# Gate and up projections of four feed-forward stages by Strassen's product, with two of four weight sums made by accumulating DMA transfers

## The edit

For 20 of the 22 hidden blocks the products with two gate blocks (then with two up blocks, each as a left and a right half of four row blocks) become one Strassen product over a 2x2 split of the operands. One side of the split is even and odd blocks of `h`, the other is the first and second 256 tokens. Seven half-products stand for the eight. Each is one unit of eight weight blocks against 256 tokens, 24 matmuls. Sums of `h` are made once per stage (`combine_dve`). The sums of weights are made per pair: `a22+a21` and `a21+a11` by a transfer that accumulates into the buffer (`add_weights`, GpSimd's queue), and two more by VectorE in the same buffer, one after the other (`sum_2_dve`, `sum_4_dve`). Five plain and two accumulating transfers feed a pair. Partial products are copied out of PSUM by ScalarE and added by VectorE. The modulation vectors are laid out anew: one during the gate and up units and five during the down units of the first two stages, four during the down units of the third. The hardware loops of these stages become straight code.

The diff, cut to its core (`z, b, w` are the buffers `xr`; blank lines are left out):

```diff
+            x, y = (raw_slots[(cur.r + k) % RAW] for k in range(2))
+            z, b, w = pair_slots
+            for j in range(PAIRS):
+                own[L, j] = u = cur.u
+                for r in range(7):
+                    prod.plan(("u", u + r))
+                cur.u += 7
+                summed.plan(*[(L, j, k) for k in (2, 4)])
+                cur.added += 16
+                snap.plan(*[(L, j, k) for k in ("p1", "p5", "u2", "u3")])
+                joined.plan(*[(L, j, k) for k in ("g1", "v2", "g2", "m2", "m1")])
+                value.plan((L, j, 1), (L, j, 2))
+                d = cur.d
+                plan_pair_load(L, j, "a11", x, d, u, (summed.sem, summed.at((L, j, 2))))
+                plan_pair_load(L, j, "a12", y, d + 1, u + 3, (summed.sem, summed.at((L, j, 4))))
+                plan_pair_load(L, j, "a21", z, d + 2, None, (lo_ready, u + 5))
+                plan_pair_load(L, j, "a22", b, d + 3, None, (lo_ready, u + 6))
+                plan_pair_load(L, j, "last", w, d + 3, u + 6, (lo_ready, u + 7))
+                for k, r in ((2, 2), (4, 5)):
+                    source[u + r] = (b.tile, summed.sem, summed.at((L, j, k)))
+                for k, r, slot in ((0, 1, b), (1, 4, z)):
+                    source[u + r] = (slot.tile, added[k], cur.added)
+                negated.add(u + 2)
+                cur.d += 4
...
+        ADA_GATE = {"ffn0": 2, "ffn1": 8}
+        ADA_DOWN = {"ffn0": range(3, 8), "ffn1": range(9, 14), "ffn2": range(14, 18), "ffn3": ()}
...
+        def pair_pe(pe, L, j):
+            u = own[L, j]
+            of_a, of_b, of_c = pair_banks(j)
+            def product(r, b, moving, first):
+                pe.wait_ge(lo_ready, u + r + 1)
+                for half in range(2):
+                    mm = three_passes(pe, psum[:, b, HALF * half:HALF * half + HALF],
+                                      unit_blocks(u + r, range(4 * half, 4 * half + 4)), moving,
+                                      first=(first and half == 0), skip=True)
+                prod.give(mm, ("u", u + r))
+            def bank_free(name):
+                if j >= 2:
+                    pe.wait_ge(joined.sem, joined.at((L, j - 2, name)))
+                elif j == 1:
+                    pe.wait_ge(evac.sem, evac.at(("g", own[L, "g"] + 3)))
+            bank_free("m1")
+            product(0, of_b, moving_h(0, 0), True)
+            bank_free("g2")
+            if j == 0:
+                pe.wait_ge(combined_lo.sem, combined_lo.at((L, U)))
+            product(1, of_c, moving_t(U), True)
+            pe.wait_ge(snap.sem, snap.at((L, j, "p1")))
+            if j == 0:
+                pe.wait_ge(combined_lo.sem, combined_lo.at((L, T2)))
+            product(2, of_b, moving_t(T2), False)
+            bank_free("g1")
+            product(3, of_a, moving_h(1, 0), True)
+            pe.wait_ge(snap.sem, snap.at((L, j, "u2")))
+            product(4, of_b, moving_t(T3), False)
+            product(5, of_c, moving_h(1, 1), False)
+            pe.wait_ge(snap.sem, snap.at((L, j, "u3")))
+            if j == 0:
+                pe.wait_ge(combined_lo.sem, combined_lo.at((L, T4)))
+            product(6, of_b, moving_t(T4), False)
...
-            b = 4
-            for times, j in segments:
-                with pe.Fori(0, times) as i:
-                    for k in range(8):
-                        pe.wait_ge(lo_ready, i * 8 + (u0 + b + k + 1))
-                        pe.wait_ge(evac.sem, i * 8 + (g0 + b + k - 4 + 1))
-                        three_passes(pe, bank(g0 + k), unit_blocks(u0 + k, range(NC)),
-                                     chunks_of(h_hi, h_lo, range(NC))).then_inc(prod.sem, 1)
...
+            for j in range(PAIRS):
+                pair_pe(pe, L, j)
...
+        def sum_2_dve(dve, L, j):
+            if j < PAIRS:
+                loaded(dve, L, j, "a11")
+                summed.give(dve.tensor_tensor(xr[:, 1], xr[:, 1], home[L, j, "a11"][0].tile, ALU.add), (L, j, 2))
+        def sum_4_dve(dve, L, j):
+            loaded(dve, L, j, "a12")
+            summed.give(dve.tensor_tensor(xr[:, 1], xr[:, 1], home[L, j, "a12"][0].tile, ALU.add), (L, j, 4))
...
+        def pair_dve(dve, L, j):
+            u, final = own[L, j], j == PAIRS - 1
+            split_lo(dve, u + 3)
+            if j:
+                products_dve(dve, L, j - 1)
+            split_lo(dve, u + 4)
+            sum_4_dve(dve, L, j)
+            if final:
+                a_lo_dve(dve, L, 0)
+            split_lo(dve, u + 5)
+            if j < NC and L in ADA_GATE:
+                ada_rows(dve, ADA_GATE[L], ada_acc, [j])
+            if final:
+                if L in ADA_GATE:
+                    ada_close_dve(dve, ADA_GATE[L])
+                a_lo_dve(dve, L, 1)
+            split_lo(dve, u + 6)
+            if final:
+                a_lo_dve(dve, L, 2)
+            gate_sum_dve(dve, L, j, 0)
+            split_lo(dve, u + 7)
+            if final:
+                a_lo_dve(dve, L, 3)
+            split_lo(dve, u + 8)
+            sum_2_dve(dve, L, j + 1)
+            up_sum_dve(dve, L, j)
+            if final:
+                a_lo_dve(dve, L, 4)
+            gate_sum_dve(dve, L, j, 1)
+            split_lo(dve, u + 9)
+            if final:
+                a_lo_dve(dve, L, 5)
...
+        def combine_dve(dve, L):
+            even, odd = (h_full[:, side:NC:2] for side in range(2))
+            first, second = slice(0, HALF), slice(HALF, S)
+            dve.wait_ge(full.sem, full.at((L, NC - 1)))
+            combined.give(dve.tensor_tensor(t_sum[:, U], even[:, :, first], even[:, :, second], ALU.subtract), (L, U))
+            combined.give(dve.tensor_tensor(t_sum[:, T3], odd[:, :, second], even[:, :, second], ALU.subtract), (L, T3))
+            dve.wait_ge(combined.sem, combined.at((L, U)))
+            combined.give(dve.tensor_tensor(t_sum[:, T2], t_sum[:, U], odd[:, :, second], ALU.add), (L, T2))
+            dve.wait_ge(combined.sem, combined.at((L, T2)))
+            combined.give(dve.tensor_tensor(t_sum[:, T4], t_sum[:, T2], odd[:, :, first], ALU.subtract), (L, T4))
+            for x in (U, T3, T2, T4):
+                dve.wait_ge(combined_hi.sem, combined_hi.at((L, x)))
+                combined_lo.give(dve.tensor_tensor(t_lo[:, x], t_sum[:, x], t_hi[:, x].bitcast(F32), ALU.subtract),
+                                 (L, x))
...
+            products_dve(dve, L, PAIRS - 1)
+            a_lo_dve(dve, L, 6)
+            a_lo_dve(dve, L, 7)
+            for k in range(24):
+                i, ks = k // 4, (2 * (k % 4), 2 * (k % 4) + 1)
+                if k:
+                    split_lo(dve, u1 + k + LEAD)
+                if k < 3:
+                    a_lo_dve(dve, L, 8 + k)
+                if k >= 7 and k % 4 == 3 and k // 4 <= len(mods):
+                    ada_close_dve(dve, mods[k // 4 - 1])
+                if i < len(mods):
+                    ada_rows(dve, mods[i], (ada_acc, ada_odd)[i % 2], ks)
+                if k == 21:
+                    next_columns(dve, own_order, L)
+                if k % 3 == 2:
+                    post_chunk_dve(dve, own_order, L, k // 3, g1, y_ffn)
...
+        def add_weights(pool, L, j):
+            if j == PAIRS:
+                return
+            for name, other, k in (("a22", "a21", 0), ("a21", "a11", 1)):
+                slot = home[L, j, name][0]
+                pool.wait_ge(*own[L, j, name])
+                pool.dma_start(slot.tile, stream[home[L, j, other][2]], accum_op=ALU.add).then_inc(added[k], 16)
+        def ada_piece(pool, t):
+            pool.wait_ge(ada_used, t - 1 - NC)
+            pool.dma_start(ada_raw[:, t % 2], ada[t]).then_inc(ada_loaded[t % 2], 16)
+        def ffn_pool(pool, L):
+            add_weights(pool, L, 0)
+            for j in range(PAIRS):
+                add_weights(pool, L, j + 1)
+                if j < NC and L in ADA_GATE:
+                    ada_piece(pool, ADA_GATE[L] * NC + 2 + j)
+            if ADA_DOWN[L]:
+                for t in range(ADA_DOWN[L][0] * NC + 2, min((ADA_DOWN[L][-1] + 1) * NC + 2, 18 * NC)):
+                    ada_piece(pool, t)
+        def ffn_sp(sp, L):
+            u = own[L, "u"]
+            for m in range(4):
+                fetch(sp, u + m)
+            for j in range(PAIRS):
+                fetch(sp, (L, j, "a11"))
+                fetch(sp, (L, j, "a12"))
+                if L == "ffn3" and j == 0:
+                    sp.wait_ge(prod.sem, prod.at(("u", u - 1)))
+                fetch(sp, (L, j, "a21"))
+                fetch(sp, (L, j, "a22"))
+                fetch(sp, (L, j, "last"))
+            for k in range(24):
+                fetch(sp, own[L, "down"] + k)
```

More of the change, by code:

```diff
@@ L179, in kernel_program, with y_ffn, a_two, a_two_lo @@
         ada_acc = at("ada_acc", [P, D])
+        ada_odd = nc.alloc_sbuf_tensor_at("ada_odd", [P, D], F32, offset=ta_base)
         shift_acc = nc.alloc_sbuf_tensor_at("shift_acc", [P, D], F32, offset=ta_base)
         BY_PE = 2
-        top[0] = region
```

(182 more changed lines are left out.)

364 lines of the change are left out of this document (208 added, 156 removed).

## The computation

```python
D_MODEL = 1024; SEQ = 512; D_FF = 11 * D_MODEL // 4; N_MOD = 9

def swiglu(h, w_in, w_out):
    gate, up = jnp.split(h @ w_in, 2, axis=-1)
    return (jax.nn.silu(gate) * up) @ w_out

def modulated_sublayer(x, mod, g_pre, g_post, fn, weight):
    shift, scale, gate = mod[:, 0], mod[:, 1], mod[:, 2]
    h = rmsnorm(x, g_pre) * (1.0 + scale) + shift
    y = rmsnorm(fn(h), g_post)
    return x + weight * (1.0 + gate) * y
...
    sc = jax.nn.silu(c)
    for i in range(DEPTH):
        mod = (sc @ ada_w[i] + ada_b[i]).reshape(B, N_MOD, D_MODEL)[:, :, None, :]
        x = modulated_sublayer(x, mod[:, 0:3], g[0], g[1],
                               lambda h: swiglu(h, ffn_w_in[i, 0], ffn_w_out[i, 0]), 0.5)
```

## The kernel as it stood

| | before |
|---|---|
| time, median of 3 runs (lowest to highest) | 3120.8 us (3117.79 to 3121.87) |
| span of the profiled execution | 3119.5 us |
| TensorE busy | 2998.4 us (96%), 14714 matmuls |
| VectorE busy | 1690.3 us (54%) |
| ScalarE busy | 1169.4 us (37%) |
| GpSimd busy | 624.8 us (20%) |
| chain that ended last, by engine | TensorE 58%, issue 24%, VectorE 8%, GpSimd 6%, DMA 3% |
| high part of one unit (`w_hi`, ScalarE) | 1048 ns each, x256 |
| issue of one `ada_raw` transfer on GpSimd | 528 ns each, x126 |
| `ada_raw`, 512 KB, from issue to landing | 4.7 us median, x128 |

### One profiled run, no edit

One profiled execution on the slowest core, in us unless ns is written; L12 is line 12 of the kernel. 1 busy time (PEld: TensorE's weight loads), 2 busy tenths in 40 slices (PEclk: granted clock), 3 DMA queues, 4 the chain that ended last, 5 costly groups with the idle time before them and its releaser, 6 DMA issues.

```text
span 3119.5 us, 40915 instructions
## 1 busy us (share of the span) xinstructions
PE 2998.4 (96%) x14714; PEld 2485.1 (80%) x14714; DVE 1690.3 (54%) x2741; ACT 1169.4 (37%) x2047; POOL 624.8 (20%) x369
## 2 busy tenths in 40 slices
PE   7999989999999999979999999999999999999999
PEld 7888878888888888757788888787788777877887
DVE  5545567554565334689531113378477533966763
ACT  3223233222232222466432222364444324544442
POOL 1100002010000000100334443313322233042223
PEclk9999999999999999999999999999999999999999
DMA  5655531555535233210222232302211222032113
GB/s 213 197 180 168 173 109 55 189 192 167 172 115 175 95 101 104 66 28 14 68 81 94 95 107 88 122 28 75 95 48 48 87 99 91 19 107 65 48 48 108
DMA packets 88668, 322.52 MB, mean 103 GB/s; under 512 B 10320, under 2 KB 11088, under 8 KB 87888
## 3 DMA queue, kind: packets, MB, share of 16 engines
q1 hardware_dynamic: 65024, 233.65, 23.1%
q0 software_dynamic: 19520, 71.31, 6.7%
q10 hardware_dynamic: 3984, 15.64, 1.5%
HBM read 312.18 MB, written 6.29 MB: 102 GB/s over the span
## 4 chain that ended last, share of the span: by engine, by line
PE 58%; issue 24%; DVE 8%; POOL 6%; DMA 3%; ACT 2%; ACTq 0%; POOLq 0%; SPq 0%; DVEq 0%
PE psum L379 47%; POOL w_lo L360 6%; PE psum L2190 3%; PE psum L1093 2%; PE psum L436 1%; DMA ada_raw<-ada_in 1%; PE psum L1060 1%; DMA raw<-stream_in 1%; PE psum L447 1%; PE psum L743 1%; DVE pt_lo L1158 1%; DVE tb L498 1%; DVE small L1139 1%; DVE h_lo L507 1%; DVE ta L647 1%
## 5 line engine op out<-in xcount | busy, mean ns | idle before, releaser
L360 POOL TENSOR_TENSOR w_lo<-raw,w_hi 128x1024 fp32r<-128x1024 f32 x221 | 536.2, 2434 | 1605.2 <-ACT w_hi L334 1423.4
L379 PE MATMUL psum<-h_hi,w_hi 128*128 128x512 f32 x1824 | 499.8, 400 | 27.8 <-DVE h_lo L507 9.5
L379 PE MATMUL psum<-h_hi,w_lo 128*128 128x512 f32 x1824 | 488.2, 394 | 0.0
L379 PE MATMUL psum<-h_lo,w_hi 128*128 128x512 f32 x1824 | 486.1, 392 | 0.0
L379 PEld LDWEIGHTS psum<-h_hi,w_hi 128*128 128x128 f32 x1824 | 345.0, 190 | 116.6 <-DVE h_lo L507 15.7
L379 PEld LDWEIGHTS psum<-h_hi,w_lo 128*128 128x128 f32 x1824 | 345.8, 190 | 75.2
L379 PEld LDWEIGHTS psum<-h_lo,w_hi 128*128 128x128 f32 x1824 | 343.7, 188 | 75.5
L348 ACT ACTIVATE w_hi<-raw 128x1024 fp32r<-128x1024 f32 x256 | 258.1, 1048 | 162.2 <-DMA raw<-stream_in 161.9
L354 DVE TENSOR_TENSOR w_lo<-raw,w_hi 128x1024 fp32r<-128x1024 f32 x192 | 228.0, 1221 | 110.7 <-ACT w_hi L348 104.4
L334 ACT ACTIVATE w_hi<-raw 128x1024 fp32r<-128x1024 f32 x177 | 185.5, 1052 | 207.1 <-PE psum L379 108.4
L869 ACT ACTIVATE a_hi<-tb 128x512 f32 (+1 forms) x88 | 55.6, 632 | 547.8 <-DVE tb L914 547.8
(11 more groups left out here) (460 smaller groups left out, 4806.0 us busy)
## 6 DMA issues: line engine op xcount, KB each, us to landing
raw<-stream_in SPq DMA_DIRECT2D x433, 512.0 KB, 3.7
ada_raw<-ada_in POOLq DMA_DIRECT2D x128, 512.0 KB, 4.7
ada_first<-ada_in POOLq DMA_DIRECT2D x4, 1024.0 KB, 17.3
ada_first<-ada_in SPq DMA_DIRECT2D x4, 1024.0 KB, 22.2
x_held<-X ACTq DMA_DIRECT2D x2, 2048.0 KB, 6.8
X<-x_held ACTq DMA_DIRECT2D x2, 2048.0 KB, 8.4
X<-xT_in ACTq DMA_DIRECT2D x1, 2048.0 KB, 9.5
out_x<-X SPq DMA_DIRECT2D x8, 256.0 KB, 2.5
```

The costliest lines, as they stand in the source:

```text
L360: pool.tensor_tensor(w_lo[:, u % RING], raw[:, u % RAW], w_hi[:, u % RING].bitcast(F32), ALU.subtract).then_inc(lo_ready, 1)
L379: mm = pe.matmul(dst, w[wi], m[mi], start=(first and n == 0), stop=(last and n == total - 1), skip_group_check=skip)
```

## Timing with the edit

The edit cost 5.3% of the run time.

The changed kernel takes 3287.93 us (median of 4 runs, 3281.21 to 3294.65), against 3121.34 us before (3117.79 to 3123.96). The ratio is 1.0532, with a 95% interval of 1.051 to 1.0553: 167 us slower. The profiled execution spans 3292.9 us, 173.4 us more than before.

The account below looks back on a forecast made before the run. It took one buffer's round per pair to bound the gate and up units, and `ada_raw` buffer turns the down units: 3120.8 + 55 + 70 + 8 (sums of `h`), about 3250 us, range 3120 to 3340 us.

Parts of the forecast that it names:

- The gain of the product: Gate and up units: 168 matmuls of 256 columns take at least 20 us per pair against 22.04, at best 77 us less.
- The round of the buffer: Gate and up units: one buffer goes round once per pair, 22 us, or 24 us if accumulating or sharing costs 1 to 2.
- the 50 to 60 us: Gate and up stages: the loss predicted over 40 pairs from one buffer's round; 55 us stands in the sum.
- 8 us for the sums of `h`: Start of four stages: making the sums of `h` costs about 2 us each, 8 us in the sum.
- the forecast's own links: One buffer's round per pair: load 3.7 us, accumulating load at least 4.7, split 2.3, VectorE up to the release 11.
- The strongest way to the other side: Buffer's round overlaps TensorE's lead, pairs run at 20 us, only about 50 us of down waits appear: 3095 us.
- the turn of the `ada_w` buffers: Down units: two `ada_raw` pieces per unit, 6.6 us against TensorE's 5.05, about 88 us over 20, 20 and 16 units.
- 18 us of such waits before: Down units: some 18 us of waits for buffer turns were there before the change, so only 70 us is added.
- a turn of 6.6 us: Down units, one `ada_raw` buffer: 4.70 us of transfer, about 0.6 us to issue, 1.29 us of work.
- the 5.05 us beside it: Down units: TensorE's time per unit, 66 matmuls in three units, set against the buffer's turn.

## Looking back

### Why the prediction was right

**The cause.** The change is slower because two waits for transfers replace TensorE as the limit of the feed-forward stages. In the gate and up units one buffer goes through a plain load, an accumulating load, a split and two sums for each of the 40 pairs (Strassen products), 24.1 us in the mean for a pair whose matmuls need 20.0 us and which took 22.04 us before. With a second such buffer in one stage alone (its load issued earlier there), and nothing left out, that stage's gate and up part fell from 264.6 to 227.5 us and the kernel from 3287.9 to 3246.0 us. In the down units two buffers of modulation weights are refilled once per unit, and a unit takes 7.0 to 7.2 us; without these transfers (the multiply-adds stay) it takes 5.4 to 5.7 us, three down parts fell by 21, 28 and 17 us and the kernel took 3225.9 us. With both kinds of transfer left out the kernel took 3062.0 us, 60 us less than the 3122.4 us of the kernel before beside it.

**The gain of the product was right.** It was said that 168 matmuls at 0.12 us take 20 us for a pair against 22.04 us, at best 77 us over 40 pairs. With the second buffer a pair took 20.0 us (1632 matmuls in 193.96 us, 168 of them per pair). With both kinds of transfer left out the gate and up parts fell by 92 us in all, of which about 17 us are ten closings of modulation vectors (1.68 us each) that had moved to the down units; the other 75 us are the product's.

**The round of the buffer was right, and what was made of it was not.** Said: 3.7 us of load, at least 4.7 us of accumulation, 2.3 us of split, 11 us in VectorE's order, so 22 us at least and 24 us with accumulating dearer by 1 to 2 us. Measured: 24.1 us in the mean of the four stages, and in one round of the trace 3.91 us, 0.28 us to issue, 7.79 us, and 13.4 us for all the rest. The accumulating transfer into this buffer took 6.1 us in the mean, 1.4 us over the bound. With the same transfer made without the addition it took 5.0 us, the round 22.9 us, and the gate and up parts gave back 42 us. But 40 rounds of 24 us are 78 us over 40 of 22.04 us, not the 50 to 60 us that the forecast took. It also had no term for the ten modulation vectors that leave these units, whose closings (the matmuls that end each of them) are 17 us less work for TensorE. With 8 us for the sums of `h`, a term that no run shows alone, the forecast's own links give 69 us. It took 63 us, and 64 us were measured: that the two are so near is in part luck. The strongest way to the other side was that the round would hide in TensorE's lead; it can't: the trace shows a round with no matmul in it, longer than TensorE's work for a pair, and it comes back with every pair.

**The down units lose more than forecast, and for more reasons.** 70 us were forecast, as 88 us for the turn of the `ada_w` buffers less 18 us of such waits before; 112 us were measured. The term for the turn held where the turns go: a unit took 7.09, 7.24 and 6.99 us with the transfers and 5.46, 5.42 and 5.69 us without, 87 us over the 54.5 units between the first and the last multiply-add of the three stages. Its two sides were both too low, a turn of 6.6 us by about 0.5 us and the 5.05 us beside it by 0.42 us, the closing of one modulation vector in every four units. But leaving the transfers out gave back only 66 us. Behind the last multiply-add TensorE still needs 14.0, 16.2 and 37.9 us with the transfers and 24.3, 24.3 and 41.2 us without: where no transfer holds VectorE it runs ahead of TensorE (in the first stage it waits for TensorE for 20.9 us, against 4.1 us with the transfers), and the waits use up this lead first, 22 us in the three stages. The forecast left it out. The 18 us to subtract weren't there at all. The chain of waits of the kernel before goes through such transfers, but TensorE was busy for 125.2 of the 126.4 us of its first down part, so its lead hid them; the two down parts with such work (126.4 and 125.3 us) less 528 matmuls at 0.2295 us (121.2 us) and two closings (3.4 us) each leave 2.6 us in sum. Two more things were left out of the forecast. Ten closings of modulation vectors move into the down units, 17 us. And with the transfers left out the three down parts still took 30 us more than their matmuls and closings; 19 of the 30 us (6.2, 6.3 and 6.2 us) are TensorE's waits for the low parts of the hidden values at the start of a stage. In the other 11 us TensorE is busy; some of it is the half clock behind these waits, where in the first stage 12 matmuls took 5.14 us in place of 2.75 us. So 66 + 17 + 30 - 3, and 2.5 us in the fourth stage, are the 112 us.

**The total.** 3250 us was forecast and 3287.9 us measured; the 38 us between are nearly the 42 us by which the down units were under-sized. The near hit of the gate and up units, by two errors that cancel, helped.

**TensorE's clock also falls, off the path in the gate and up units and in part on it in the down units.** After the 3.2 us of idle time at the end of a pair the granted clock drops to half for a part of the next product, from 1 us after TensorE has started again. Sums of three stretches of the kernel after, with the clock as the third column from the end:

```profile
193.70:196.93 3.23, 0.06 (x2) 0.03 (x1) 1.37 (x2) 1.58 (x2) 0.00 (x0) 1.00 0.97 266
196.93:201.35 4.42, 4.42 (x24) 4.41 (x25) 3.93 (x5) 3.26 (x5) 0.00 (x0) 0.62 0.39 134
201.35:206.00 4.65, 4.65 (x40) 4.65 (x40) 4.11 (x5) 1.81 (x3) 0.00 (x0) 1.00 0.00 0
```

24 matmuls take 4.42 us in the second, against 2.8 us at full clock. The Trainium skill, page "TensorE: Matmul & The Clock Gate", section "What's actually happening", says that the array runs at half its 2.4 GHz when it has been idle. The trace agrees: four matmuls take 0.85 us from 197.95 us on and 0.47 us at full clock. The granted clock is 0.5 there, 1.2 of 2.4 GHz. In this pair it costs nothing by itself, since its chain holds no matmul. In the first down part of the changed kernel the clock is at half for 24 of the 160.5 us, and one such piece lies in the chain of waits, 18 matmuls in 6.92 us that take 4.1 us at 0.2295 us each. What share of the down units' loss is the clock's own was not separated from the waits that bring it about.

### What to carry to other kernels

Fewer multiplications only help while the operands come faster than TensorE eats them: write down the round of every reused buffer, from release to release with all loads, splits and in-place sums, and compare it with TensorE's new time, not its old one. An in-place sum makes a buffer's round longer by each link, and a second buffer where the round is longest is worth more than the arithmetic saved: here it made one stage 37 us shorter, where the product alone gives some 19 us a stage. When side work is moved from one stage to another, price its transfers there at the rate the new stage asks for (two 512 KB pieces per 5 us unit), with what TensorE does for it.

### What the runs showed of the hardware

- Two transfers of 512 KB that accumulate into SBUF, issued back to back, landed in 6.1 us (the first) and 8.3 us (the second) in the mean, and plain ones in their place in 5.0 and 5.8 us. Issued apart, in the stage with the spare buffer, the accumulating ones landed in 5.7 and 5.5 us in the median. The same 13.63 MB on the software queue held 30.2% of the sixteen DMA engines' time with two thirds or so of it accumulating, and 17.4% without. The Trainium skill, page "DMA: Bandwidth & Descriptors", section "SDMA does more than copy", says that the DMA engines have small compute units in line with the data. No run here shows where the addition is made, only what it costs.
- Matmuls of 256 columns with full 128x128 weights follow each other at 0.118 to 0.119 us with weight loads in between, and those of 512 columns at 0.2295 us, half of which is 0.115 us. The 75% more weight loads per pair (168 for 96) come with some 3% more time per column, about 0.6 us of the 20 us of a pair.
- In the down units the refills of `ada_raw`, two for each unit beside its own 512 KB, took between 3.7 and 7.5 us to landing in the first stage, with a median of 4.3 us. In the kernel before, where 16 pieces went with 24 units, it was 3.8 to 6.0 us with a median of 4.7 us. So a unit is not longer because each transfer is slower. What makes single ones take 7 us isn't shown.
